# Two neighbouring weight rows in one partition, and transposes that read every second column

**Trace summary.** How to read it: one execution, slowest core, us unless ns; L and a number is a source line. 1 busy time by engine, 2 the same in 40 slices (tenths; PEclk the granted TensorE clock), 3 DMA queues, 4 the chain that set the end, 5 groups by cost and what they waited for, 6 DMA issues and landing times.

```text
span 1394.3 us, 14827 instructions
## 1 busy us (share of the span) xinstructions
PE 1329.2 (95%) x5767; PEld 578.5 (41%) x5767; DVE 430.2 (31%) x697; ACT 263.6 (19%) x456; POOL 36.5 (3%) x54
## 2 busy tenths in 40 slices
PE   7999899999999999999999999999999999999986
PEld 5666577755433333333333333333333333333332
DVE  4589744423322121221212122121212212121333
ACT  2665341201211101011110111101011111101023
POOL 3000110010000000000000000000000000000000
PEclk9999999998999999999999999999999999999999
DMA  9333154094499999999999999999999999999941
GB/s 284 107 91 93 64 150 151 24 334 166 165 376 409 410 410 410 409 410 410 409 410 410 410 409 410 410 409 410 410 410 409 410 410 409 410 410 410 409 169 38
DMA packets 139609, 448.32 MB, mean 322 GB/s; under 512 B 8620, under 2 KB 35872, under 8 KB 139584
## 3 DMA queue, kind: packets, MB, share of 16 engines
q1 hardware_dynamic: 138768, 446.83, 82.6%
q0 software_dynamic: 816, 1.15, 0.4%
HBM read 444.12 MB, written 3.84 MB: 321 GB/s over the span
## 4 chain that ended last, share of the span: by engine, by line
PE 45%; SPq 43%; DVE 5%; issue 3%; DMA 2%; ACT 2%; ACTq 0%; DVEq 0%
SPq L378 43%; PE bank L1593 16%; PE bank L1263 8%; PE bank L1605 3%; PE bank L1492 2%; PE bank L1663 2%; PE bank L1376 2%; PE bank L1554 2%; DMA ring<-in_w_up 1%; PE bank L1587 1%; PE bank L1535 1%; PE bank L1297 1%; PE bank L1396 1%; PE bank L1241 1%; ACT hnT L709 0%
## 5 line engine op out<-in xcount | busy, mean ns | idle before, releaser
L1593 PE MATMUL bank<-ring,hnT 128*64 128x512 f32 x3072 | 683.9, 594 | 28.0 <-DMA ring<-in_w_up 17.6
L1593 PEld LDWEIGHTS bank<-ring,hnT 128*64 128x64 f32 x3072 | 221.8, 137 | 458.3 <-issue 403.2
L1263 PE MATMUL bank<-hnT,ring 128*128 128x320 f32 x576 | 167.2, 442 | 0.5 <-DVE hnT L776 0.5
L1158 DVE TENSOR_SCALAR zT<-bank 128x512 f32<-128x512 f32 x32 | 22.1, 692 | 447.7 <-PE bank L1593 447.7
L1263 PEld LDWEIGHTS bank<-hnT,ring 128*128 128x128 f32 x576 | 107.4, 192 | 44.3 <-issue 5.4
L1605 PE MATMUL bank<-att,zT 128*128 128x512 f32 (+1 forms) x204 | 97.8, 614 | 1.3 <-ACT att L714 1.3
L1160 DVE TENSOR_SCALAR zT<-bank 128x512 f32<-128x512 f32 x32 | 22.1, 692 | 249.1 <-PE bank L1593 249.1
L1554 PE MATMUL bank<-xkv,zT 128*64 128x512 f32 x396 | 90.8, 592 | 0.0
L1173 DVE TENSOR_TENSOR zT<-zT,bank 128x512 f32<-128x512 f32 (+1 forms) x102 | 69.9, 685 | 51.4 <-PE bank L1605 51.4
L714 ACT ACTIVATE att<-bank 64x512 f32<-64x512 f32 x64 | 37.9, 592 | 233.0 <-PE bank L1593 232.3
L682 ACT ACTIVATE hnT<-bank 128x512 f32<-128x512 f32 x33 | 19.7, 597 | 312.3 <-PE bank L1554 312.3
(11 more groups left out here) (365 smaller groups left out, 863.4 us busy)
## 6 DMA issues: line engine op xcount, KB each, us to landing
ring<-in_w_gate SPq DMA_DIRECT2D x128, 1024.0 KB, 18.2
ring<-in_w_up SPq DMA_DIRECT2D x128, 1024.0 KB, 18.5
ring<-in_w_down SPq DMA_DIRECT2D x128, 1024.0 KB, 18.5
ring<-in_w_in SPq DMA_DIRECT2D x18, 1024.0 KB, 5.4
ring<-in_w_out SPq DMA_DIRECT2D x4, 1024.0 KB, 9.3
ring<-in_w_ple_gate SPq DMA_DIRECT2D x4, 1024.0 KB, 18.6
ring<-in_w_ssm_up SPq DMA_DIRECT2D x2, 1024.0 KB, 5.6
ring<-in_state_ml_c SPq DMA_DIRECT2D x4, 512.0 KB, 6.7
```

The source lines that it names most:

```text
L1158: V.tensor_scalar(mg, bank[0][:, :], LIMIT, None, ALU.min).then_inc(g_ready, 1)
L1263: last = mm_(bank[z_bank(n)][:, 0:NT], wz[:, k, half * P:half * P + P], hn3[:, k, :], start=k == 0, stop=k == KD - 1)
L1593: last = mm_(dst[64 * hf:64 * hf + 64, :], srcT[:, (k % 4) * P + 64 * (k // 4):(k % 4) * P + 64 * (k // 4) + 64], w3(s, 2, D)[:, k % 2, 51 ...
```

**Old kernel.**

- median of three runs: 1394.39 us
- profiled execution: 1396.1 us, span 1394.3 us
- TensorE (PE) busy: 1329.2 us, 95%
- VectorE, ScalarE busy: 430.2, 263.6 us
- granted TensorE clock, mean: 0.991
- DMA: 448.32 MB, 322 GB/s over the span, 410 GB/s through the experts
- chain that ended last: PE 45%, SyncE's DMA issues 43% (all of it line 378)
- idle time of PE before the expert products (line 1593): 28.0 us, of it 17.6 behind the loads of the up weights

**Task.**

```python
def rmsnorm(x, g):
    return x * lax.rsqrt(jnp.mean(x * x, axis=-1, keepdims=True) + RMS_EPS) * g
# h += merge(S5 branch, mLSTM branch) @ W_out
# h += MoE(RMSNorm(h)): top 4 of 32 experts, softmax over their router logits;
#      an expert is down(swiglu(x @ w_gate + b_gate, x @ w_up + b_up))
# h += sigmoid(RMSNorm(h) @ W_ple_gate) * (p @ W_ple_proj)
# y  = RMSNorm_final(h)
```

**Patch.** The expert weights, the router's and the gate of the last branch are laid out so that partition p of a slot holds rows 2p and 2p+1 of its 256 rows, 8 KB in sequence. To match, the transposes of the normed activations (rounds 1 and 2), of the gathered tokens and of the hidden values read every second column of 256. The gains g_ffn and g_ple leave the common table (64 columns in place of 80) and are loaded in the paired order by two small transfers of their own.

```diff
@@ -121,8 +121,9 @@
             at[0] += w
             return small[:, at[0] - w:at[0]]
 
-        vec = sm(80)
-        V_LDT, V_ARE, V_AIM, V_GMIX, V_GFFN, V_GPLE, V_D, V_BGLU = 0, 16, 32, 48, 56, 64, 72, 76
+        vec = sm(64)
+        gpair = sm(16)
+        V_LDT, V_ARE, V_AIM, V_GMIX, V_D, V_BGLU = 0, 16, 32, 48, 56, 60
 
         def v(off, n):
             return vec[:, off:off + n]
@@ -267,7 +269,10 @@
         def w3(s, k, n):
             return ring[:, s * SW:s * SW + k * n].rearrange("p (k n) -> p k n", k=k)
 
-        wexp = [t[n][0].rearrange("e (k p) n -> e p k n", p=P) for n in ("w_gate", "w_up", "w_down")]
+        wexp = [t[n][0].rearrange("e (t p i) n -> e t p i n", p=P, i=2) for n in ("w_gate", "w_up", "w_down")]
+
+        def paired(x, j):
+            return x[:, 256 * (j // 2) + j % 2:256 * (j // 2) + 256:2]
         USED0 = [5, 4, 4, 4, 3, 3, 0, 0, 1, 1, 1, 2]
         ZSTAGE = [range(6, 12), range(12, 18), range(18, 23), range(23, 28)]
         ZHEAD = [(29, 30), (31, 32), (33, 34), (35,)]
@@ -295,8 +300,7 @@
             fl = "(a b) -> a b"
             for r0, name, n in ((V_ARE, "ssm_a_re", 16), (V_AIM, "ssm_a_im", 16)):
                 sp.dma_start(vec_rows[r0:r0 + n, :], t[name][0].rearrange("(k g) s -> k (g s)", g=2)).then_inc(vec_full, 16)
-            for r0, name in ((V_GMIX, "g_mix"), (V_GFFN, "g_ffn"), (V_GPLE, "g_ple")):
-                sp.dma_start(vec_rows[r0:r0 + 8, :], t[name][0].rearrange(fl, b=P)).then_inc(vec_full, 16)
+            sp.dma_start(vec_rows[V_GMIX:V_GMIX + 8, :], t["g_mix"][0].rearrange(fl, b=P)).then_inc(vec_full, 16)
             sp.dma_start(vec_rows[V_D:V_D + 4, :], t["ssm_d"][0].rearrange("(j g) h -> j (g h)", g=8)).then_inc(vec_full, 16)
             sp.dma_start(vec_rows[V_BGLU:V_BGLU + 4, :], t["ssm_b_glu"][0].rearrange(fl, b=P)).then_inc(vec_full, 16)
             sp.dma_start(ssq[0:16, 0:2], t["ssm_log_dt"][0].rearrange("(k g) -> k g", g=2)).then_inc(vec_full, 16)
@@ -314,6 +318,9 @@
             sp.dma_start(cst[:, P:], t["cst"][:, P:]).then_inc(cst_full, 16)
             for ch_ in range(1, 15):
                 load_z(ch_)
+            for n, name in enumerate(("g_ffn", "g_ple")):
+                sp.dma_start(gpair[:, 8 * n:8 * n + 8].rearrange("p (t i) -> p t i", i=2),
+                             t[name][0].rearrange("(t p i) -> p t i", p=P, i=2)).then_inc(gpair_full, 16)
             sp.wait_ge(z_done, 20)
             load(3, t["ssm_w_glu"][0].rearrange("(k p) n -> p k n", p=P), 4, 512)
             for i in range(2):
@@ -335,7 +342,7 @@
             load(0, rows256("w_ml_up", 1))
 
             def load_first(s):
-                load(s, wexp[s // 4][0, :, 2 * (s % 4):2 * (s % 4) + 2, :])
+                load(s, wexp[s // 4][0, s % 4])
 
 
             for h in range(H):
@@ -363,7 +370,7 @@
                 load_first(s)
             sp.wait_ge(zeroed, 10)
             sp.dma_start(btab[1][0:NE, :], t["b_up"][0]).then_inc(bt_full, 16)
-            sp.dma_start(wr_sb.rearrange("p (k e) -> p k e", k=KD), t["w_router"][0].rearrange("(k p) e -> p k e", p=P)).then_inc(wr_full, 16)
+            sp.dma_start(wr_sb.rearrange("p (t i e) -> p t i e", t=4, i=2), t["w_router"][0].rearrange("(t p i) e -> p t i e", p=P, i=2)).then_inc(wr_full, 16)
             sp.wait_ge(out_done, 5)
             load(11, rows256("w_ple_proj", 0))
             for s in range(8, RING):
@@ -374,8 +381,7 @@
             def load_pass(e, n):
                 for s in range(RING):
                     wait_read(sp, s, n)
-                    k = 2 * (s % 4)
-                    sp.dma_start(w3(s, 2, D), wexp[s // 4][bass.ds(e, 1), :, k:k + 2, :].rearrange("a p k n -> (a p) k n")).then_inc(slot_full[s], 16)
+                    sp.dma_start(w3(s, 2, D), wexp[s // 4][bass.ds(e, 1), s % 4].rearrange("a p i n -> (a p) i n")).then_inc(slot_full[s], 16)
 
             with sp.Fori(1, NE) as p:
                 load_pass(p, p)
@@ -388,7 +394,7 @@
 
             for s in range(4):
                 wait_read(sp, s, extra + NE)
-                sp.dma_start(w3(s, 2, D), t["w_ple_gate"][0, 256 * s:256 * s + 256].rearrange("(k p) n -> p k n", p=P)).then_inc(slot_full[s], 16)
+                sp.dma_start(w3(s, 2, D), t["w_ple_gate"][0, 256 * s:256 * s + 256].rearrange("(p i) n -> p i n", i=2)).then_inc(slot_full[s], 16)
             wait_read(sp, 8, extra + NE)
             sp.dma_start(gfin, t["g_final"].rearrange("(a n) -> a n", a=1).to_broadcast([P, D])).then_inc(gfin_full, 16)
             yp = o["yp"][0].rearrange("(t p) d -> t p d", p=P)
@@ -769,26 +775,26 @@
                 root(r, tt)
                 V.tensor_scalar(x3[:, tt, :], src[:, tt, :], rstd[:, tt:tt + 1], None, ALU.mult).then_inc(xn_ready, 1)
 
-            def hnT_evac(r, tt, g):
+            def hnT_evac(r, tt, gain):
                 w = TW[tt]
                 for b in range(2):
                     dve.wait_ge(xT_done, 6 * r + 2 * tt + b + 1)
                     V.tensor_tensor(hn3[:, 4 * b:4 * b + 4, tt * P:tt * P + w],
                                     bank[(2 * tt + b) % 4][:, :].rearrange("p (k n) -> p k n", k=4)[:, :, 0:w],
-                                    v(g + 4 * b, 4).unsqueeze(2).to_broadcast([P, 4, w]), ALU.mult).then_inc(hnT_ready, 1)
+                                    gain[:, 4 * b:4 * b + 4].unsqueeze(2).to_broadcast([P, 4, w]), ALU.mult).then_inc(hnT_ready, 1)
 
 
             for tt in range(TT):
                 rms(0, tt, x3)
 
-            dve.wait_ge(vec_full, 16 * 8)
+            dve.wait_ge(vec_full, 16 * 6)
             V.tensor_copy(vec_rows[0:16, :].rearrange("p (g s) -> p g s", g=2),
                           ssq[0:16, 0:2].unsqueeze(2).to_broadcast([16, 2, ST])).then_inc(ldt_ready, 1)
             dve.wait_ge(vecT_done, 1)
-            V.tensor_copy(vec, bank[4][:, 0:80]).then_inc(vec_ready, 1)
+            V.tensor_copy(vec, bank[4][:, 0:64]).then_inc(vec_ready, 1)
             dve.wait_ge(vec_ready, 1)
             for tt in range(TT):
-                hnT_evac(0, tt, V_GMIX)
+                hnT_evac(0, tt, v(V_GMIX, 8))
 
 
             dve.wait_ge(par_act, 1)
@@ -1036,12 +1042,14 @@
                 dve.wait_ge(up_dve, KD + n + 1)
                 V.tensor_tensor(Z(ZGS + n), Z(ZGS + n), Z(ZGM + n), ALU.add).then_inc(merged, 1)
 
+            gffn = gpair[:, 0:8]
             dve.wait_ge(res_full, 32)
             dve.wait_ge(zeroed, 12)
             for tt in range(TT):
                 w = TW[tt]
                 if tt == 2:
-                    hnT_evac(1, 0, V_GFFN)
+                    dve.wait_ge(gpair_full, 32)
+                    hnT_evac(1, 0, gffn)
                 for hf in range(2):
                     dve.wait_ge(out_done, min(2 * tt + hf + 1, 5))
                     A = acc[0:w, tt, 512 * hf:512 * hf + 512]
@@ -1053,9 +1061,9 @@
                             dve.wait_ge(shifted, 1)
                         V.tensor_tensor(A, A, bank[4 + (2 * tt + hf) % 4][0:w, :], ALU.add).then_inc(h_ready, 1)
                 if tt == 2:
-                    hnT_evac(1, 1, V_GFFN)
+                    hnT_evac(1, 1, gffn)
                 rms(1, tt, acc)
-            hnT_evac(1, 2, V_GFFN)
+            hnT_evac(1, 2, gffn)
 
 
             dve.wait_ge(rl_done, TT)
@@ -1083,8 +1091,6 @@
             def p_evac(n):
                 dve.wait_ge(pw_done, n + 1)
                 V.tensor_copy(p_all, bank[4][:, 0:384]).then_inc(pw_ready, 1)
-
-            gffn = v(V_GFFN, 8)
 
             def select(e):
                 V.tensor_tensor(sel, c("slot").unsqueeze(1).unsqueeze(2).to_broadcast([P, TT, 2, SLOTS]),
@@ -1207,7 +1213,7 @@
                 dve.wait_ge(acc_add, extra * 6 + (6 * NR + 2 + 2 * (tt + 1)))
                 rms(2, tt, acc)
             for tt in range(TT):
-                hnT_evac(2, tt, V_GPLE)
+                hnT_evac(2, tt, gpair[:, 8:16])
 
             def final(tt):
                 root(3, tt)
@@ -1238,14 +1244,15 @@
                         pe.wait_ge(hnT_ready, 6 * r + b + 1)
                     for k in range(4):
                         kk = 4 * b + k
-                        last = tr(bank[(2 * tt + b) % 4][:, k * P:k * P + P], x3[:, tt, kk * P:kk * P + P], ident)
+                        src = paired(x3[:, tt, :], kk) if r else x3[:, tt, kk * P:kk * P + P]
+                        last = tr(bank[(2 * tt + b) % 4][:, k * P:k * P + P], src, ident)
                     last.then_inc(xT_done, 1)
 
             pe.wait_ge(ident_full, 16)
             for tt in range(2):
                 transposes(0, tt)
             pe.wait_ge(ldt_ready, 1)
-            tr(bank[4][:, 0:80], vec_rows[0:80, :], ident[0:80, 0:80]).then_inc(vecT_done, 1)
+            tr(bank[4][:, 0:64], vec_rows[0:64, :], ident[0:64, 0:64]).then_inc(vecT_done, 1)
             transposes(0, 2)
 
             def z_tile(n, beside=None):
@@ -1558,7 +1565,7 @@
             def gather_T(n):
                 pe.wait_ge(xs_ready, n + 1)
                 for j in range(4):
```

(5 more changed lines are left out.)

**Outcome.** New time over old: 0.986, so faster.

| | before | after |
|---|---|---|
| median (lowest to highest), us | 1394.87 (1392.77 to 1398.69, 4 runs) | 1376.22 (1376.01 to 1377.38, 4 runs) |
| ratio | | 0.986, 95% interval 0.9842 to 0.9878 |
| span of the profiled execution, us | 1394.3 | 1374.2 |
| DMA packets | 139609 | 90457 |
| busy TensorE | 95% | 97% |

The account below looks back on a forecast made before the run. TensorE was taken to bound until about 700 us, expert loads from there to 1338 us. Savings of 25 us (TensorE's pace), 26 us (loads) and 18 us (idle time) led to 22 us off: 1372 us, range 1365 to 1394.

Parts of the forecast that it names:

- The main step: Expert stretch, 700 to 1338 us: 8 KB pieces load faster, 30.7 to 29.8 us per expert, until TensorE's 29.5 us binds.
- 25 us by TensorE's pace: Expert stretch, 698 to 1338 us: about 20.8 experts each save 1.2 us at TensorE's 29.5 us per expert, 25 us.
- 26 by the rate of the loads: Expert loads: faster loads save 0.87 us per expert over nearly 30 experts, 26 us in all.
- 18 by idle time: From about 700 us: gain by TensorE's idle time alone, 1.6 against 6.2 us of each 160, 18 us.
- the step to 22: Whole kernel: 22 us taken off, after bounds of 25 and 26 us and 18 us by idle time; 1372 us predicted.
- the loads bind from 700 us on and TensorE before that: Expert stretch: TensorE busy 158.4 of 160 us until about 700 us, then 153.8; loads at 410 GB/s bind until 1338.
- The estimate of 311 ns for an 8 KB piece: Expert loads: a line through 1 KB (46.9 ns) and 4 KB (160 ns) gives about 311 ns, 422 GB/s, 29.8 us per expert.
- second support: For the 8 KB rate: constants with 7.6 KB rows passed at 414 to 442 GB/s in slices early on.
- the transposes with every second column stay mostly hidden: Strided operand that TensorE loads ahead, eight transposes per expert: mostly hidden, no cost in the sum.
- the case against the change: Loads gain nothing; strided weight loads add some 0.1 us per expert before 700 us and at the end: 1396 us.
- the part behind the experts stays as it is: Behind the expert stretch: the sum had no term for this part, so no change in its time was counted.
- The way to a slower kernel: Expert loads: the chip cuts 8 KB runs into the same 4 KB pieces, giving 1396 us; chance of slower 0.10.

Follow-up runs that it names:

- with the last part put back: Changed kernel with the 24 transposes behind the experts reading neighbouring columns and the gate's weights in 4 KB rows again: 1376.07 us.
- with only the last part's reads added: Kernel before plus 8 KB expert loads, with only the 24 transposes behind the experts reading every second column and gate weights as 8 KB: 1372.74 us.

**Why the prediction was right, and where its sum was off.**

The forecast was 1372 us, within 1365 to 1394; 1376.22 us was measured, so 18.65 us of gain for 22. The main step, that pieces of 8 KB load faster and TensorE's pace then caps the gain, came true. That the size came so near is in part luck: the sum had 25 us by TensorE's pace, 26 by the rate of the loads and 18 by idle time, no term of its own for the step to 22, and nothing for the two losses below.

**The main cause: one piece of 8 KB passes a DMA engine in 310.8 ns, two of 4 KB take 320.0, and the loads had been the bound for the last two thirds of the expert stretch.** The kernel before with nothing but the new layout of the expert weights took 1371.64 us against 1395.63 us beside it, 24.0 us less. With the changed kernel's loads cut into 4 KB pieces of nearly the same rows the time was 1397.09 us, no gain. With the whole change except the new expert loads, which were the old 4 KB ones, it was 1397.49 us, no gain either. The loads moved 410 GB/s in 4 KB pieces and 422 in 8 KB ones.

- *That the loads bind from 700 us on and TensorE before that:* right; the first wait for a load in the kernel before comes after 730 us. After the change TensorE is busy 158.59 us of 160 from 538 us and from 1018 us alike, where before it had fallen to 153.8 us from 698 on; its waits for the up weights went from 17.6 us to none.
- *The estimate of 311 ns for an 8 KB piece, 422 GB/s, from a line through the 1 KB and 4 KB pieces:* right, 310.8 ns and 422 GB/s. Its second support, constants in 7.6 KB rows that passed at 414 to 442 GB/s, was weak: from 9 to 12.6 us, where those slices lie, 581 of 700 packets were under 2 KB. The Trainium skill, DMA: Bandwidth & Descriptors, section Where 436 GB/s comes from, puts the ceiling of the 16 ports at 435 GB/s. The trace agrees with it as a limit: from 4 to 8 KB the time grows by 150.8 ns for 4096 bytes, 27.2 bytes per ns on each engine, which on 16 engines is 435 GB/s; the rest, 9.2 ns for each piece by this line through two sizes (an estimate), keeps the rate below it. Slices under a microsecond are too short to judge a limit by; one of the kernel before reads 442.
- *That TensorE's own pace, 29.5 us for an expert, then caps the gain at about 25 us:* right in kind and size. The layout alone shortened the expert stretch by 23.95 us (973.12 to 949.17): 17.6 us of waits for the up weights, and 6.4 us by which the expert products were busy less. The 18 us by idle time had only the first. With half of the expert bytes left out, the changed kernel took 1376.83 us and its expert stretch 951.29 us, against 951.30 with all of them, so no faster load can gain more here. The loads are still the slower of the two, 29.8 us for an expert against 29.5, and up loads took 15.2 us from issue to landing at 400 to 500 us but 23.3 at 1200 to 1300; the lead of the ring lasts for 32 experts.
- *That the transposes with every second column stay mostly hidden:* this term was mis-sized. The sum had nothing for it, though the case against the change had some 0.1 us for an expert where TensorE is the bound. After the change TensorE is the bound throughout: the expert stretch is 951.3 us with these reads (the whole change, with half of the bytes, and with the last part put back) and 949.2 us without them (the layout alone, and with only the last part's reads added), 2.1 us, or 0.07 us for an expert. From 480 to 1300 us the transposes were busy 3.0 us more for 27 experts, and shorter waits for ScalarE's copy gave 1.2 us back. With the old 4 KB loads little of it showed: the stretch was 0.7 us longer than before, and the time was 1397.49 us with a ratio of 1.0009 (0.9991 to 1.0026).
- *That the part behind the experts stays as it is:* it grew by 2.08 us in the profiled runs. The forecast gave this part no row and no term. The first 32 gate products took 16.05 us in place of 13.99: in the kernel after, the granted clock was 0.50 when they began at 1325.95 us and until about 1330 us, and in the kernel before it was back at 1.00 when they began. The strided reads right ahead of them are not what it takes, since with them undone the products took 16.15 us. Why the clock comes back later was not settled; the profiles of two kernels without any strided read show 13.99 us, those of six with some show 14.93 to 16.27.
- *The way to a slower kernel, that the 8 KB runs are cut into 4 KB pieces:* it did not happen. The packets went from 139609 to 90457. With the pieces cut to 4 KB the kernel took 1397.09 us, where the forecast had 1396 for that case.

The sum in hindsight, by the profiled spans: 23.95 us in the expert stretch by the layout, less 2.13 us for the strided reads, plus 0.36 us ahead of it, less 2.08 us behind it, makes 20.10 us. The medians give 18.65 us, as the profiled run of before lay 1.2 us above its median and that of after 0.2 us below.

**What to carry to other kernels.**

When two engines are within a few per cent of each other, compute both paces per unit of work from the trace (here 30.7 us of loads against 29.5 us of products for an expert): the gain of speeding up one is capped by the other. Ask too how long the buffers carry the slower one: here it is still 0.3 us behind with each expert, and only the end of the 32 experts keeps that hidden. Costs on the engine that becomes the bound must be counted in full, even where the profile of before hides them. A layout whose partition holds one long run of memory saved a fixed time for every piece less, here an estimated 9.2 ns on 160; cutting the pieces again without changing the bytes, and leaving out half of the bytes, are two short runs that show which limit is at work.

**What the runs showed of the hardware.**

Reading every second float32 column as the operand that TensorE loads ahead made that load slower. The groups of the transposes from 480 to 1300 us (of the hidden values, then of the gathered tokens, and the weight loads of the former), of the kernel before and then of the kernel after (busy us, mean ns):

```profile
L1616 PE MATMUL bank<-cst,hnT 128*128 128x128 f32 x108 | 17.0, 280 | 0.0
L1561 PE MATMUL bank<-cst,hnT 128*128 128x128 f32 x108 | 16.2, 273 | 0.0
...
L1616 PEld LDWEIGHTS bank<-cst,hnT 128*128 128x128 f32 x108 | 11.9, 140 | 11.4 <-issue 11.4
```

```profile
L1623 PE MATMUL bank<-cst,hnT 128*128 128x128 f32 x108 | 18.8, 296 | 0.0
...
L1568 PE MATMUL bank<-cst,hnT 128*128 128x128 f32 x108 | 17.4, 283 | 0.0
...
L1623 PEld LDWEIGHTS bank<-cst,hnT 128*128 128x128 f32 x108 | 15.0, 207 | 11.4 <-issue 11.4
```

The load of a 128 x 128 block went from 140 to 207 ns, and part of it comes out in the transposes: 108 of the hidden values were busy 18.8 in place of 17.0 us, 108 of the gathered tokens 17.4 in place of 16.2. The Trainium skill, SBUF — State Buffer, section Door 1: The DMA port swizzle, says that strides within a 16-byte line (up to 4 float32) are free; for this operand the measurement differs with a stride of 2.

The traffic of the loads did not slow the products: with 212 or 422 GB/s flowing in, TensorE did the same work in the same 951.3 us. The kernel before spread more from run to run than the kernel after, 1391.11 to 1400.81 us over the 26 runs beside the experiments against 1376.01 to 1377.38 us over 4. That the loads are the reason is not shown: the numbers of runs differ, two kernels with strided transposes and 4 KB loads were already 4.2 us apart where the first expert products began (362.89 and 367.10 us), and a kernel paced by TensorE spread from 1367.27 to 1374.18 us.
